# Two weight subtractions moved ahead of a router, and zero matmuls in place of start flags

### What does this kernel compute?

```python
def conv_glu_ffn(n, w_up, conv_w, conv_b, w_down):
    gate, up = jnp.split(n @ w_up, 2, axis=-1)
    ...
    return (jax.nn.silu(conv) * up) @ w_down

def hier_moe(h, w_group, b_group, w_expert, b_expert, w_gate, w_up, w_down):
    t = h.reshape(B * S, D)
    g_prob = jax.nn.softmax((t @ w_group + b_group).astype(jnp.float32), axis=-1)
    p_sel, g_idx = lax.top_k(g_prob, 1)
    ...
    for g in range(N_GROUPS):
        a = jnp.einsum('nd,edf->nef', t, w_gate[g])
        b = jnp.einsum('nd,edf->nef', t, w_up[g])
        hid = jax.nn.silu(a) * b * combine[:, g, :, None]
        y = y + jnp.einsum('nef,efd->nd', hid, w_down[g])
```

### What was edited?

On VectorE, the subtractions of chunks `c0 + 13` and `c0 + 14` of a layer of experts (`c0` is its first chunk) are taken out of the routing and from behind it, and are put ahead of the whole routing, as `plain(c0 + C_MOE - 1, 2)`. ScalarE's copies of these two chunks stay where they are, ahead of its part in the routing. On TensorE, the sums are no longer begun by a matmul with the start flag: 128x128 zero matmuls begin them, 16 in each feed-forward network and 8 in each group of experts, and the first iteration of the feed-forward loop is no longer written out ahead of the loop.

```diff
                 tt(A3(1, NG), g_log, wide(0, NG), ALU.subtract).then_inc(r_sub, 1)
-                split(C_LAYER[l] + C_MOE - 1 + AHEAD)
 
                 dve.wait_ge(place_done, l + 1)
...
                 route(l, lambda: gathered(0))
-                split(c0 + AHEAD)
                 dve.wait_ge(comb_ready, l + 1)
                 hidden(e0, comb[:, 0, 0:1])
...
                 low(t_layer(l, 3), xl, xh, lambda k: ps("norm2_g", l * KT + k, l * KT + k + 1))
+                plain(c0 + C_MOE - 1, 2)
                 moe(l)
...
-            def down(c, off, buf, last, first=False):
+            def clear():
+
+                for i in range(4):
+                    for j in range(4):
+                        mm(B[i][:, j * P:(j + 1) * P], zero[:, :], zero[:, :], start=True, stop=False, skip_group_check=True)
+
+            def down(c, off, buf, last):
...
-                                          first and k == 0, last and k == 1, skip_group_check=True)
+                                          False, last and k == 1, skip_group_check=True)
...
-                def turn(i, j):
-                    c = c0 + 2 + 3 * j
-                    for u in range(2):
-                        up(i * 4 + (f0 + 2 + 2 * j + u), u, c + u, i * 2)
-                    pe.wait_ge(g_low, i * 4 + (f0 + 2 * j + 2))
-                    down(c + 2, i * 2, j, False, isinstance(i, int) and j == 0)
-
+                clear()
                 up(f0, 0, c0, 0, (T_F0, T_F1)[l])
                 up(f0 + 1, 1, c0 + 1, 0)
-                for j in range(2):
-                    turn(0, j)
-                with pe.Fori(1, (NFB - 1) // 2) as i:
+                with pe.Fori(0, (NFB - 1) // 2) as i:
                     for j in range(2):
-                        turn(i, j)
+                        c = c0 + 2 + 3 * j
+                        for u in range(2):
+                            up(i * 4 + (f0 + 2 + 2 * j + u), u, c + u, i * 2)
+                        pe.wait_ge(g_low, i * 4 + (f0 + 2 * j + 2))
+                        down(c + 2, i * 2, j, False)
...
-                def down_sums(e, c, off, last, first=False):
+                def down_sums(e, c, off, last):
...
-                                          wl[:, u, lo:lo + 512], first and k == 0, last and k == 1, skip_group_check=True)
+                                          wl[:, u, lo:lo + 512], False, last and k == 1, skip_group_check=True)
...
                 def turn(e, c, off, g, last=False, first=None):
                     up(e + 1, c, off, g, lambda: turn_hid(e))
-                    if first:
-                        pe.wait_ge(ys_ready, 2 * (g0 + first))
-                    down_sums(e, c + 2, off, last, first is not None)
+                    if first is not None:
+                        if first:
+                            pe.wait_ge(ys_ready, 2 * (g0 + first))
+                        clear_sums()
+                    down_sums(e, c + 2, off, last)
```

### Where does the old version spend its time?

How to read it: one execution, slowest core, us unless ns; L and a number is a source line. 1 busy time by engine, 2 the same in 40 slices (tenths; PEclk the granted TensorE clock), 3 DMA queues, 4 the chain that set the end, 5 groups by cost and what they waited for, 6 DMA issues and landing times.

```text
span 1581.2 us, 23156 instructions
## 1 busy us (share of the span) xinstructions
PE 1497.4 (95%) x8036; PEld 1262.4 (80%) x8036; DVE 1142.6 (72%) x1885; ACT 928.5 (59%) x1522; POOL 32.6 (2%) x68
## 2 busy tenths in 40 slices
PE   7998999999999999989979999999899899999997
PEld 5877999978778999977868887878678678787875
DVE  6665666667675666665668898888655688888886
ACT  5354554454555544456447777777555467677774
POOL 0000000000010000010000000000000000000000
PEclk9999999999999999999989999999997999999999
DMA  7422544444313445441318989898520369898894
GB/s 310 180 81 81 190 183 183 189 160 184 136 54 135 185 175 197 186 153 65 131 60 326 362 315 357 311 362 335 211 107 29 132 252 354 320 349 320 336 337 191
DMA packets 46831, 336.82 MB, mean 213 GB/s; under 512 B 5344, under 2 KB 5472, under 8 KB 6432
## 3 DMA queue, kind: packets, MB, share of 16 engines
q1 hardware_dynamic: 46656, 335.49, 56.1%
q0 software_dynamic: 96, 0.30, 0.1%
HBM read 334.72 MB, written 1.05 MB: 212 GB/s over the span
## 4 chain that ended last, share of the span: by engine, by line
PE 85%; DVE 6%; ACT 4%; issue 2%; DMA 1%; POOL 1%; DVEq 0%; ACTq 0%; SPq 0%; POOLq 0%
PE bank L1241 24%; PE bank L1243 24%; PE bank L1242 23%; PE bank L1464 2%; PE bank L1356 2%; DVE w_low L704 2%; PE bank L1475 2%; PE bank L1364 1%; ACT w_high L350 1%; PE bank L1507 1%; DMA raw<-stream 1%; ACT tok L360 1%; PE bank L1313 1%; PE bank L1289 1%; PE bank L1300 1%
## 5 line engine op out<-in xcount | busy, mean ns | idle before, releaser
L704 DVE TENSOR_TENSOR w_low<-raw,w_high 128x1024 fp32r<-128x1024 f32 (+2 forms) x630 | 734.7, 1212 | 189.0 <-ACT w_high L350 187.1
L350 ACT ACTIVATE w_high<-raw 128x1024 fp32r<-128x1024 f32 (+2 forms) x630 | 623.6, 1044 | 115.0 <-PE bank L1243 72.9
L1241 PE MATMUL bank<-w_high,x_high 128*128 128x512 f32 (+1 forms) x928 | 378.1, 407 | 6.8 <-DVE rope_b L976 2.7
L1243 PE MATMUL bank<-w_high,x_low 128*128 128x512 f32 (+1 forms) x928 | 366.0, 394 | 0.0
L1242 PE MATMUL bank<-w_low,x_high 128*128 128x512 f32 (+1 forms) x928 | 363.8, 392 | 0.0
L1241 PEld LDWEIGHTS bank<-w_high,x_high 128*128 128x128 f32 x928 | 176.9, 191 | 47.2 <-issue 7.9
L1243 PEld LDWEIGHTS bank<-w_high,x_low 128*128 128x128 f32 x928 | 176.4, 190 | 38.6
L1241 PE MATMUL bank<-x_high,w_high 128*128 128x256 f32 (+1 forms) x712 | 202.7, 285 | 3.3 <-DVE x_low L724 3.0
L1242 PEld LDWEIGHTS bank<-w_low,x_high 128*128 128x128 f32 x928 | 177.1, 191 | 34.8 <-issue 1.4
L1243 PE MATMUL bank<-x_high,w_low 128*128 128x256 f32 (+1 forms) x712 | 202.1, 284 | 0.0
L1242 PE MATMUL bank<-x_low,w_high 128*128 128x256 f32 (+1 forms) x712 | 202.1, 284 | 0.0
(11 more groups left out here) (240 smaller groups left out, 1402.1 us busy)
## 6 DMA issues: line engine op xcount, KB each, us to landing
raw<-stream SPq DMA_DIRECT2D x314, 1024.0 KB, 4.8
const_sb<-const SPq DMA_DIRECT2D x1, 2070.0 KB, 14.5
residual<-x SPq DMA_DIRECT2D x2, 512.0 KB, 4.0
final_gain<-fgain SPq DMA_DIRECT2D x2, 512.0 KB, 10.7
out<-residual SPq DMA_DIRECT2D x2, 512.0 KB, 2.6
small_sb<-small SPq DMA_DIRECT2D x1, 765.0 KB, 6.0
rope_a<-router POOLq DMA_DIRECT2D x2, 144.0 KB, 3.4
const_sb<-const SPq DMA_DIRECT2D x1, 136.0 KB, 4.3
```

Of the source, the lines that this page charges most:

```text
L350: nc.scalar.activation(wh[:, u, cols], raw[:, u, cols], ACT.Copy).then_inc(w_high, 1)
L704: ins = tt(wl[:, u, cols], raw[:, u, cols], wh[:, u, cols].bitcast(F32), ALU.subtract)
L1241: mm(o, ah, bh, start=start, stop=False, **kw)
L1243: return mm(o, al, bh, start=False, stop=stop, **kw)
```

### How long did it take before?

| what | value |
|---|---|
| median of 3 executions | 1582.86 us (1575.62 to 1602.57) |
| profiled execution: time | 1582.86 us |
| profiled execution: span | 1581.2 us |
| TensorE busy | 1497.4 us (95%) |
| VectorE busy | 1142.6 us (72%) |
| ScalarE busy | 928.5 us (59%) |
| `w_low` subtractions on VectorE | 734.7 us, 630 of 1212 ns on average |
| share of the chain that ended last | TensorE 85%, VectorE 6%, ScalarE 4% |

### What was expected?

Bounds: TensorE's saturated stream in the experts and the serial routing chain ahead of it. Routing 7 us, expert clears 9 to 13 (taken somewhat under the lower row) and feed-forward 2 were summed to about +15 us: 1597 us, range 1585 to 1610.

### Did it help?

Change in run time: +1.0%.

The changed kernel takes 1.0103 times the time of the kernel before (95% interval 1.0076 to 1.013). On the 1575.62 us of the kernel before in the same comparison that is 16.2 us more (12.0 to 20.5). The forecast of 1597 us, 14 us above the median it started from, has the right direction and about the right size.

What follows compares the result with a forecast made beforehand.

Steps and rivals of the forecast that it cites:

- The bias add starts 4.4 us later: VectorE ahead of the routing: four half-chunk subtractions end at about 806.9 us, so the add at 802.50 starts some 4.4 us later.
- About 1 us comes back: Between choice of groups and places: VectorE's pair lasted until 806.95 us, TensorE's last place product until 805.93; about 1 us returns.
- The pair removed behind the routing gives nothing: Behind the chain: VectorE was idle 4.77 us there until ScalarE released the first expert, so removing the pair gains nothing.
- The routing takes 3.4 us more in each layer: Routing chain: the later bias add less the returned 1 us makes about 3.4 us in each of two layers, 7 us in all.
- The experts' 64 zero matmuls cost 9 to 13 us: TensorE's saturated stream in the experts: eight zero matmuls in each of eight groups, 0.14 to 0.2 us each, 9 to 13 us.
- The lower bound of 0.14 us: Unit price of an expert zero matmul, taken from transposes: 1.09/8 = 0.14 us.
- The upper bound of 0.2 us: Unit price of an expert zero matmul, taken from the gather: 6.57/32 = 0.2 us.
- products of zeros may be cheaper: Experts: plain products of zeros may cost less than the rows say; the sum takes them somewhat under the lower row.
- The 32 feed-forward zero matmuls cost 2 us: Two feed-forward stages: the zero matmuls stand before a wait for the normalised tiles and should half hide, costing 2 us.
- The rival: A later wait of the chain swallows the subtractions' delay, clears run in gaps; 1 us returned per layer, near 1581 us.

### Why was the prediction right, and where its terms were off?

The change costs 16.2 us (12.0 to 20.5), and two causes of similar size make it up. First, VectorE works in program order, and the two weight subtractions, moved ahead of the router's bias add, hold back the chain that the first expert waits for: bias add, choice of groups, places, gather. With the move alone, the rows of that chain are as late as in the changed kernel, the bias add by 4.4 us. Over eight traced executions of two layers, four with the move and four without, the routing takes 34.5 us on average with the move and 30.4 us without it: 4.1 us in each of two layers, 8 us in all. Where the last part of the routing ran at the same clock, the difference is 4.5 us (35.7 against 31.2, at 1.2 GHz) and 4.3 us (32.4 against 28.1, at 2.4 GHz). Second, the zero matmuls that begin each expert group's sums run in a TensorE that has no idle time (busy in all of 100 us in the middle of the experts, before and after). With them alone the experts of a layer take 288.5 us against 285.6, and doubling them gives 292.3: about 3 us per layer for 32 of them, 6 us in all. Together that is 14 us, inside the measured interval.

- **The bias add starts 4.4 us later.** Right: 4.36 us in the first layer. The add waits for nothing but VectorE itself, which has just ended the four half-chunk subtractions.
- **About 1 us comes back, since the pair of subtractions that stood between the choice of groups and the places is gone.** This step failed. The bias add is 4.4 us late, and VectorE begins the first `pick`, which needs the places, 4.5 us late (15.3 us after the last normalised row, 10.8 before), so nothing came back. The forecast kept the 1.27 us that TensorE's place products took before. With the subtractions ahead they ran at half the clock in seven of eight routings and took 2.3 us; without the move that happened in one of eight. The clock falls in every routing, 7.9 to 10.9 us after the last normalised row where nothing was moved; the place products ended 9.5 us after it there, and the move puts their start at 12.6 us, behind the fall. What lowers the clock is open: 40 zero matmuls in TensorE's wait ahead of these products left them slow in one layer. In the other layer of that run they were mostly fast, VectorE began the first `pick` at 14.5 us, 3.7 us late, and 0.7 us did come back.
- **The pair removed behind the routing gives nothing.** Right: VectorE's idle time ahead of the first expert's hidden product grew from 4.77 to 7.13 us, by the 2.35 us that were removed.
- **The routing takes 3.4 us more in each layer.** Near on average (4.1 us) but not in each: the changed kernel's routings took 35.7 and 32.5 us, 4.5 and 1.3 us more than in the first trace of the kernel before. The second delay was smaller because TensorE stayed at 2.4 GHz in the last part of that routing, where the first trace of the kernel before had it at 1.2 GHz. A second trace of the kernel before had the full clock there too and took 28.5 us, so this gain is not the change's.
- **The experts' 64 zero matmuls cost 9 to 13 us.** Mis-sized: 0.11 us each, 6 to 7 us for 64. The lower bound of 0.14 us was the busy time of eight transposes divided by eight, which holds the last one's latency as well; the step from one to the next is what a saturated stream pays. The upper bound of 0.2 us was read from a gather at a granted clock of 0.50, while the experts run at 1.00, where a gather takes 0.12 us per product. The forecast's reason for going lower, that products of zeros may be cheaper, is not borne out: the gather multiplies real data.
- **The 32 feed-forward zero matmuls cost 2 us.** Mis-sized: they cost nothing that shows. They fit in a wait of TensorE, and from the last residual addition to the first hidden product the first network takes 17.15 us with and without them.

The forecast's terms, 7, 9 to 13 and 2 us, add up to 18 to 22 us and not to its 15. That sum takes some 6 us for the experts' zero matmuls, below its own lower bound and from no row. The measured 6 to 7 us agree with it, but not for the reason given; the routing term was 1 to 2 us too small and the feed-forward term 2 us too large. That the total came so near is in good part luck. The rival, a chain that swallows the delay and zero matmuls that run in gaps, is refuted for both large terms and holds only in the feed-forward networks.

The trace alone would have given 11.1 us, the difference between the two first spans. Stages that the change does not touch moved as well: the first attention took 2.5 us more in the changed kernel's trace, and the second feed-forward network 2 us less, which it also did with the subtractions moved alone and the start flags kept, so that is not a gain of the zero matmuls.

### What carries over to other kernels?

On an engine that works in program order, work without a near deadline belongs behind the head of a serial chain, where the engine would idle, even if its inputs are ready ahead of it; look at the engine's idle time before the chain's first instruction (0.64 us here) and compare it with what is to be put there (4.6 us). An instruction that only begins a sum is free in a stream with a wait and costs its full step in a stream without one: 16 zero matmuls cost nothing that shows ahead of a feed-forward network, and 1.74 us in a group of experts. When a unit price is read from a row, the granted clock of that row belongs to it: the same gather product cost 0.2 us at 0.50 and 0.12 us at 1.00. Compare traces stage by stage and take more than one of the same program, since the clock alone moved a routing by 2.7 us.

### What was not expected of the hardware?

A 128x128 zero matmul took 0.11 us from one to the next, while 512-column products follow each other at 0.23 us: a quarter of the columns, but half the time, both at a granted clock of 1.00. The Trainium skill, page "TensorE: Matmul & The Clock Gate", section "LDWEIGHTS (loading the stationary operand)", gives a weight load as its columns divided by 1.2, in ns; for 128 columns that is an estimate of 107 ns, with which the measured 0.11 us agrees at 1.00. At 0.50 the trace differs from it: there the 128-column products of the first gather took 0.2 us each (6.57 us for 32), so the step follows the clock, and the estimate does not. That the weight load sets the pace at 1.00 is a reading that fits; no run here changed the load alone.

The granted clock fell to 1.2 GHz in the first routing of the run with the filled wait, where TensorE had worked through 40 zero matmuls for 4.58 us just before: the stretch from 808 to 810 us, in which they end, has 1.00, and that from 811 to 814 us has 0.50. Without the filling it fell in the same part of the routing. What lowers it is open.
